# A bidirectional chunked state-space scan: GpSimd's skip product moved behind the state's decay, and VectorE's steps put in another order

### What is the reference?

```python
def ssd_scan(X, dt, A, B, C):            # one direction; chunked
    Xd = X * dt
    A_cs = cumsum(dt * A)                # within a chunk
    Lmat = exp(where(tri, A_cs[l] - A_cs[s], -inf))
    CB = einsum("bclgn,bcsgn->bgcls", C, B)
    Y_diag = einsum("bgrcls,bcsgrp->bclgrp", CB[:, :, None] * Lmat, Xd)
    states = einsum("bcsgn,bgrcs,bcsgrp->bcgrpn", B, exp(A_cs[-1] - A_cs), Xd)
    step: carry -> carry * exp(A_cs[-1]) + states[c]     # prev = carry before the step
    Y_off = einsum("bclgn,cbgrpn,bgrcl->bclgrp", C, prev, exp(A_cs))
    return Y_diag + Y_off

y = y_f + y_b + X * d_skip               # forward, backward and the skip
```

### What does the change do?

On GpSimd the skip product of a chunk is issued behind the decay of the state instead of ahead of it. On VectorE the order within a loop round changes. Before, round k drained pair k-1, weighed step k+1, added the diagonal part k-1 to y, and then, if the pair was an "out", added `tmp` to y. Now round k weighs step k, adds the diagonal part k-1, drains pair k-1 and at once adds `tmp`; the weighing of step k+1 follows in the next round. So between two drains the addition of `tmp` now comes ahead of the weighing, and the diagonal part that follows the weighing is one step later than before. No arithmetic is added or removed.

```diff
 @block.gpsimd
                 nc.gpsimd.tensor_tensor(Xdd[n % 2][:], X[:, c, :]..., V["dtd"]..., ALU.mult).then_inc(x_ready, 1)
-                if n < NT:
-                    nc.gpsimd.tensor_tensor(y[:, c, :]..., X[:, c, :]..., C["dskip"]..., ALU.mult)\
-                        .then_inc(skip_ready, 1)
                 if n >= 2:
                     pool.wait_ge(exps, 3)
                     pool.wait_ge(st_ready, n - 1)
                     pool.wait_ge(o_ready, n - 1)
                     nc.gpsimd.tensor_tensor(state[d][:], state[d][:], V["eT"]..., ALU.mult).then_inc(dec_ready, 1)
+                if n < NT:
+                    nc.gpsimd.tensor_tensor(y[:, c, :]..., X[:, c, :]..., C["dskip"]..., ALU.mult)\
+                        .then_inc(skip_ready, 1)
 @block.vector
-            weigh(0)
-            for k in range(NQ):
-                kind, n = pair_at(k - 1) if k else (None, 0)
-                drain(kind, n)
-                if k + 1 < NQ:
-                    weigh(k + 1)
-                if k:
-                    out(k - 1)
-                if kind == "out":
-                    co = chunk(n % 2, n // 2 + 1)
+            for k in range(NQ + 1):
+                c, q = divmod(k, 4)
+                if k < NQ:
+                    # the body of weigh(k), unchanged
+                if k == 0:
+                    continue
+                out(k - 1)
+                kind, n = pair_at(k - 1)
+                if kind == "state":
+                    # the body of drain for a state, unchanged
+                elif kind == "out":
+                    # the body of drain for an "out" (pair -> tmp), unchanged
                     dve.wait_ge(tmp_s, n + 1)
                     dve.wait_ge(y_out, k)
                     dve.wait_ge(skip_ready, skip_at(co))
                     nc.vector.tensor_tensor(y[:, co, :], y[:, co, :], tmp[:]..., ALU.add).then_inc(off_s, 1)
                     offs = n + 1
-            out(NQ - 1)
```

More of the change, by code:

```diff
@@ L2523, in _ @@
                     .then_inc(x_ready, 1)
-                if n < NT:
-                    nc.gpsimd.tensor_tensor(y[:, c, :].rearrange("p (h d) -> p h d", d=HD),
-                                            X[:, c, :].rearrange("p (h d) -> p h d", d=HD),
-                                            C["dskip"][:].unsqueeze(2).to_broadcast(SH), ALU.mult)\
-                        .then_inc(skip_ready, 1)
                 if n >= 2:
@@ L2535, in _ @@
                         .then_inc(dec_ready, 1)
+                if n < NT:
+                    nc.gpsimd.tensor_tensor(y[:, c, :].rearrange("p (h d) -> p h d", d=HD),
+                                            X[:, c, :].rearrange("p (h d) -> p h d", d=HD),
+                                            C["dskip"][:].unsqueeze(2).to_broadcast(SH), ALU.mult)\
+                        .then_inc(skip_ready, 1)
         @block.tensor
@@ L2679, in skip_at @@
                 return 1 + (2 * c if c < NT // 2 else 2 * (NT - 1 - c) + 1)
-            def weigh(k):
+            for k in range(NQ + 1):
                 c, q = divmod(k, 4)
[L2683 to L2695, removed]
+                if k < NQ:
+                    wait_bc(dve, c)
+                    dve.wait_ge(e_ready, 4 * (2 * k + 2))
+                    nc.vector.tensor_tensor(E[2 * k % 4][:], E[2 * k % 4][:], E[2 * k % 4 + 1][:], ALU.add)\
+                        .then_inc(sum_s, 1)
+                    dve.wait_ge(sum_s, k + 1)
+                    if k >= 2:
+                        dve.wait_ge(y_ready, k - 1)
+                    nc.vector.tensor_tensor(G[k % 2][:], E[2 * k % 4][:],
+                                            CBT[:, c, q // 2:q // 2 + 1, :].to_broadcast([P, 4, P]), ALU.mult)\
+                        .then_inc(g_ready, 1)
+                if k == 0:
+                    continue
+                out(k - 1)
+                kind, n = pair_at(k - 1)
                 if kind == "state":
+                    d, i = of(n)
                     dve.wait_ge(s_ready, n + 1)
@@ L2706, in drain @@
                 elif kind == "out":
+                    d, i = of(n)
+                    co = chunk(d, i + 1)
                     dve.wait_ge(o_ready, n + 1)
@@ L2712, in drain @@
                     nc.vector.tensor_tensor(tmp[:], pair.rearrange("p (h d) -> p h d", d=HD),
-                                            V["eA"][:, d, chunk(d, i + 1), :].unsqueeze(2).to_broadcast(SH), ALU.mult)\
+                                            V["eA"][:, d, co, :].unsqueeze(2).to_broadcast(SH), ALU.mult)\
                         .then_inc(tmp_s, 1)
-            weigh(0)
-            for k in range(NQ):
-                kind, n = pair_at(k - 1) if k else (None, 0)
-                drain(kind, n)
-                if k + 1 < NQ:
-                    weigh(k + 1)
-                if k:
-                    out(k - 1)
-                if kind == "out":
-                    co = chunk(n % 2, n // 2 + 1)
                     dve.wait_ge(tmp_s, n + 1)
```

### Where does the old version spend its time?

The page is one execution under the profiler, slowest core; times in us unless marked ns, Lnnn a source line. Parts: engine busy times, 40 slices in busy tenths (PEclk is TensorE's granted clock), DMA queues, the critical chain, the costliest instruction groups (busy, mean ns, idle before and its releaser), DMA issues. The chain is left out here.

```text
span 2915.4 us, 34931 instructions
## 1 busy us (share of the span) xinstructions
PE 2578.4 (88%) x12876; PEld 2122.8 (73%) x12876; DVE 1455.9 (50%) x3337; ACT 1023.1 (35%) x2273; POOL 218.3 (7%) x236
## 2 busy tenths in 40 slices
PE   2999984699994668998898999888699999999998
PEld 2888884587894566887666888766587887888877
DVE  3121137675778876512984653168764213233235
ACT  3112125154466443312884223144443213122132
POOL 1000002000002002200220000144000000000000
PEclk9999987589898898999999999999899999999999
DMA  2112130000000005310002124100341111111113
GB/s 92 47 48 79 43 99 0 1 1 1 1 1 1 1 3 196 84 48 15 21 23 64 48 63 150 69 1 1 138 171 52 47 57 45 51 47 47 50 46 147
DMA packets 105083, 153.08 MB, mean 53 GB/s; under 512 B 35409, under 2 KB 49873, under 8 KB 104913
## 3 DMA queue, kind: packets, MB, share of 16 engines
q1 hardware_dynamic: 96464, 125.67, 14.0%
q0 software_dynamic: 3840, 12.59, 1.1%
q10 hardware_dynamic: 4608, 12.58, 1.1%
HBM read 121.44 MB, written 29.36 MB: 52 GB/s over the span
## 5 line engine op out<-in xcount | busy, mean ns | idle before, releaser
L1326 PE MATMUL banks<-mhT,mmwhi 128*128 128x512 f32 x1024 | 316.3, 390 | 3.9 <-ACT qsq L3002 2.8
L1317 PE MATMUL banks<-mmwhi,fT 128*128 128x512 f32 x1024 | 315.9, 390 | 3.7 <-ACT qsq L3002 3.7
L381 PE MATMUL banks<-g1whi,hT 128*128 128x512 f32 (+1 forms) x1024 | 302.0, 379 | 5.7 <-DVE g1wlo L347 5.7
L1301 DVE TENSOR_TENSOR mmwlo<-mmwraw,mmwhi 128x512 fp32r<-128x512 f32 x144 | 97.2, 689 | 369.3 <-ACT mmwhi L1296 369.3
L1296 ACT ACTIVATE mmwhi<-mmwraw 128x512 fp32r<-128x512 f32 x144 | 89.1, 629 | 412.8 <-DMA mmwraw<-in_w_down 207.0
L1326 PEld LDWEIGHTS banks<-mhT,mmwhi 128*128 128x128 f32 x1024 | 191.6, 188 | 45.6 <-ACT qsq L3002 4.5
L1317 PEld LDWEIGHTS banks<-mmwhi,fT 128*128 128x128 f32 x1024 | 191.8, 188 | 45.1 <-ACT qsq L3002 5.4
L381 PEld LDWEIGHTS banks<-g1whi,hT 128*128 128x128 f32 x1024 | 189.5, 189 | 41.0 <-DVE g1wlo L347 5.9
L1326 PE MATMUL banks<-mhT,mmwlo 128*128 128x512 f32 x512 | 199.4, 389 | 0.0
L1317 PE MATMUL banks<-mmwlo,fT 128*128 128x512 f32 x512 | 199.4, 389 | 0.0
L381 PE MATMUL banks<-g1wlo,hT 128*128 128x512 f32 (+1 forms) x512 | 193.8, 379 | 0.0
(11 more groups left out here) (443 smaller groups left out, 5509.9 us busy)
## 6 DMA issues: line engine op xcount, KB each, us to landing
mmwraw<-in_w_up SPq DMA_DIRECT2D x64, 256.0 KB, 2.7
mmwraw<-in_w_down SPq DMA_DIRECT2D x64, 256.0 KB, 2.6
g1raw<-in_w_in SPq DMA_DIRECT2D x56, 256.0 KB, 2.6
g3wraw<-in_w_in SPq DMA_DIRECT2D x40, 256.0 KB, 2.6
qx<-x_scratch SPq DMA_DIRECT2D x16, 512.0 KB, 6.3
xt<-in_x SPq DMA_DIRECT2D x8, 512.0 KB, 6.5
z_scratch<-zst POOLq DMA_DIRECT2D x16, 256.0 KB, 2.6
cw<-in_cmp_w SPq DMA_DIRECT2D x2, 2048.0 KB, 10.0
```

The lines of the kernel that those rows point to most:

```text
L381: last = nc.tensor.matmul(out, l, r, start=(k == 0 and i == 0), stop=(k == job.nk - 1 and i == 2))
L1301: self.nc.vector.tensor_tensor(self.lo[n][:, c], self.raw[n][:, c], f32(self.hi[n][:, c]), ALU.subtract)\
L1317: ins = self.nc.tensor.matmul(out, l, r[:, c], start=k == 0 and i == 0, stop=k == self.nk[j] - 1 and i == 2)
L1326: ins = self.nc.tensor.matmul(out, l[:, col], r, start=k == 0 and i == 0, stop=k == self.nk[j] - 1 and i == 2)
```

### What were the times without the change?

| | |
|---|---|
| median of 3 runs | 2917.16 us (2915.58 to 2919.14) |
| the profiled execution: its own time | 2917.16 us |
| the profiled execution: span of the trace | 2915.4 us |
| busy over the span: TensorE / VectorE / ScalarE / GpSimd | 2578.4 / 1455.9 / 1023.1 / 218.3 us |
| stretch 1895 to 2076 us, the scan (181 us): TensorE / VectorE / ScalarE / GpSimd busy | 158.81 / 138.96 / 81.49 / 71.45 us |
| granted TensorE clock in that stretch | 0.95 of full speed |

### What was expected?

The prediction took TensorE to pace the scan, waiting for VectorE's weighing. Late rounds lose 4 us, early rounds 17 us, about 11.5 us after overlap with transposes' waits; the sum, about 16 us, gives 2933 us, range 2923 to 2943 us.

### Faster or slower?

Slower: a run takes 1.1% more time than it did.

The changed kernel takes 2948.32 us (median of 4 runs, 2945.74 to 2951.35) against 2917.43 us before: 30.9 us more, a ratio of 1.0106 with a 95% interval of 1.0089 to 1.0124. The forecast was slower, 2933 us, with a range to 2943 us; the time lies above the range.

What follows compares the result with a forecast made beforehand.

Steps and rivals of the forecast that it cites:

- the eleven rounds that the forecast priced: In the scan, five late rounds losing 4 us in all and six early rounds losing 17 us before an offset.
- VectorE and GpSimd take turns: In the scan, a VectorE operation between SBUF tiles ends 0.54 to 1.08 us after the GpSimd operation it started under.
- The delay of a late round: TensorE's product on G starts near 14.3 instead of 13.45 us: 0.85 us lost per round, 4 us in five.
- The delay of an early round: First six rounds: tmp's addition waits for the skip product behind the decay; TensorE starts about 2.85 us later, 17 us total.
- TensorE standing still in every round with an "out" product: In the scan before the change, TensorE waits for VectorE's weighing of the next step, 0.98 us in the late round.
- the waits of the transposes for the state's addition: In four of the first six rounds, existing waits up to 1.5 us take up 4 x 1.4 us of the delay.
- about 16 us, all of it waits: Sum over the scan: 4 us late plus about 11.5 us early, expected to reach the kernel's end.

### Why the prediction missed the size: the waits were priced, the slower clock behind them was not

- **The main cause.** The change puts the addition of tmp (the drained "out" product) to y ahead of the two VectorE operations that make E and G, and TensorE's next product needs G. TensorE therefore waits for G 14 times in the scan, 29.6 us in all and up to 3.82 us at once, where its waits ahead of that product came to 8.5 us before; and behind many of these waits its products run at the lower clock. In the eleven rounds that the forecast priced, each from one drained "out" product to the next, the trace shows both: they take 158.7 us in place of 126.4 us, TensorE idle for 13.7 us more and busy for 18.6 us more with the same work. With the new order of VectorE alone the kernel took 2938.71 us against 2917.72 us; with that order, but the addition behind E and G, 2917.42 us against 2919.27 us. So the place of this one addition is the cause of the order's loss of 21.0 us. With the skip product moved behind the state's decay on GpSimd as well, the whole change took 2948.32 us against 2917.43 us.

- **That VectorE and GpSimd take turns was right.** The prediction read from the trace before that an operation of VectorE between SBUF tiles ends about half a microsecond (for 1024 columns about one) after the GpSimd operation under which it started, and built the new order from such turns. After the change the addition of tmp ran behind GpSimd's decay of the state, Xdd (X times its decay, on GpSimd) behind the addition (2.88 us in place of 2.35 us), E behind Xdd (2.38 us). The Trainium skill, page "SBUF — State Buffer", section "Who interferes with whom", says that a VectorE instruction with two SBUF inputs contends with a GpSimd instruction that reads SBUF, and in "SBUF: two separate sides" that the pair of ports is an exclusive lock. By that rule the trace agrees: the 0.69 us of E or G become 1.44 to 2.38 us where GpSimd came first, while VectorE's operations with one input in PSUM keep their time beside GpSimd (the making of tmp 1.22 us under the decay, the addition of the diagonal part 0.41 us).

- **The delay of a late round was right.** For a round without a skip product the prediction said 0.85 us. The product on G started 6.07 us after the decay in place of 5.24 us, and at full clock the round took 10.95 us in place of 10.08 us.

- **The delay of an early round was right, its cause only in part.** For a round with a skip product (GpSimd's first value of y for a chunk) the prediction said that TensorE would start 2.85 us later, because the addition of tmp now waits for the skip product behind the decay. In the whole change the product started 8.07 us after the decay in place of 5.24 us, and VectorE stood 2.80 us for the skip product. But this wait is not needed for most of the delay: with the new order and the skip product where it was before, the product still started 7.66 us after the decay, since the skip product then took a turn between E and G. And the moved skip product with the old order took 2920.38 us against 2917.72 us, no difference beyond the measurement's uncertainty. The prediction also had TensorE standing still in every round with an "out" product already before the change. The trace before shows nine such waits, all of them behind the first rounds, in which TensorE also makes transposes, and none in those; as the product started 5.24 us after the decay in both, the delay came out the same. That the waits of the transposes for the state's addition (four, 6.0 us in all) would take up a part of the delay was right: after the change there are none.

- **The step that failed: the sum added waits as if TensorE came back from them at full speed.** The prediction had about 16 us, all of it waits, and no term for the clock. In the trace after the change a wait of 3.82 us is followed by a stretch of 8.00 us with a mean granted clock of 0.57, in which the 26 products that take 4.66 us at full clock take 7.95 us; that round was 16.24 us long, against 10.08 us before, where the wait accounts for 2.83 us. Over the scan the mean clock fell from 0.95 to 0.85. The waits were sized about right: TensorE's idle time in the eleven rounds grew by 13.7 us. The term that was left out, slower products, measured 18.6 us in the same rounds, in an execution that was 8 us above the median. With products that nobody reads put into the waits, which change no other engine's work and add 113 products to TensorE's, the clock of the scan was 0.94, the same round 12.96 us, the eleven rounds 141.3 us, and the kernel took 2936.08 us against 2917.72 us. So at least about 12 us of the 30.9 us (12.2 us between the medians) are TensorE at the lower of its two levels behind the waits; the 18.4 us that are left still hold two rounds with slow products. The Trainium skill, page "TensorE: Matmul & The Clock Gate", section "What's actually happening", says that the throttled state is the default and that activity releases it. The granted clock of 1.00 ahead of the long wait and 0.57 behind it, and the 0.94 with the filled waits, agree.

- **What stays open.** The trace after the change is 2.0 us behind the one before when the scan starts, and 2.3 us more are lost ahead of the first "out" product, with no wait on tmp in it. The kernel with only the moved skip product has these 2.3 us in its trace too, and so has the one with the addition put back behind E and G (2.4 us), which is no slower; so they aren't put down to the addition. Another 2.3 us are lost behind the eleven rounds, which the prediction did not price. Which of the waits the clock falls behind is not explained.

### What carries over to other kernels?

Where two engines take turns, as VectorE and GpSimd did here, put first what the pacing engine waits for; work that only has to be done before the next round, like an addition to the output, goes behind it. Price a wait of TensorE with what comes after it: if the wait lets the clock fall, the products behind it take longer (7.95 us in place of 4.66 us in the round shown), and here that made a loss of at most about 18 us one of 31 us. Where the wait itself can't be removed, products that nobody reads can keep the clock up, and gave back 12 us here.

### What did the runs show of the hardware that was not expected?

Equal waits did not always cost the clock. After the change each of the five late rounds (those without a skip product) held the same wait of TensorE, 1.81 or 1.82 us, for VectorE's G. Three went on at full clock and took 10.94 or 10.95 us; two held slow products and took 12.57 and 14.20 us, at a mean clock of 0.86 and 0.76. In the rounds with transposes the waits were 2.69 to 3.00 us, and behind four of the five the product on G took 1.97 us, behind the other 1.11 us. The kernel before had slow rounds too: one with transposes took 13.15 us at full clock, and the round ahead of it 14.32 us at 0.88.
